# A transformer block on eight cores: the next pair's input read once in the second down stage, and one more tile with seven products for eight

**Profile.** One profiled execution on the slowest core, in us unless ns is written; L12 is line 12 of the kernel. 1 busy time (PEld: TensorE's weight loads), 2 busy tenths in 40 slices (PEclk: granted clock), 3 DMA queues, 4 the chain that ended last, 5 costly groups with the idle time before them and its releaser, 6 DMA issues.

```text
span 2484.4 us, 37770 instructions; the slowest of 8 cores (2464.8 to 2484.4 us)
## 1 busy us (share of the span) xinstructions
PE 2397.7 (97%) x13915; PEld 1336.3 (54%) x13915; DVE 1287.5 (52%) x2002; ACT 650.4 (26%) x1248; POOL 210.5 (8%) x363
## 2 busy tenths in 40 slices
PE   5999999999999999999999999999999999999995
PEld 2444444444444446788864444444444444488885
DVE  3456537455454544437645553664454554454655
ACT  3323334222222221321113333431222222211111
POOL 0000000000000000002111100000000000000121
PEclk8999999999999999999999999999999999999998
DMA  8979868989998996647988534797444444344784
GB/s 216 176 103 137 167 224 171 186 125 134 134 131 130 132 134 184 241 159 214 276 189 130 99 84 170 220 189 137 88 90 91 87 85 85 87 168 148 238 201 120
DMA packets 76086, 377.54 MB, mean 152 GB/s; under 512 B 8320, under 2 KB 10624, under 8 KB 46592
## 3 DMA queue, kind: packets, MB, share of 16 engines
q0 software_dynamic: 52720, 310.93, 62.9%
q1 hardware_dynamic: 23184, 64.19, 7.9%
HBM read 512.44 MB, written 65.01 MB: 232 GB/s over the span
## 4 chain that ended last, share of the span: by engine, by line
PE 92%; DMA 4%; DVE 2%; issue 1%; ACT 1%; SPq 0%; POOL 0%; DVEq 0%; ACTq 0%; POOLq 0%
PE bank L409 89%; DMA unit<-wd_bf 2%; DMA unit<-wst_gu 1%; DMA F<-xt 1%; PE bank L614 1%; DVE XG L444 1%; PE bank L449 1%; PE bank L886 1%; DMA unit<-wst_in 0%; ACT tt L438 0%; DVE F L441 0%; DVE unit L441 0%; PE bank L401 0%; DVE tt L441 0%; SPq L505 0%
## 5 line engine op out<-in xcount | busy, mean ns | idle before, releaser
L409 PE MATMUL bank<-XG,unit 128*128 128x512 bf16 (+1 forms) x8000 | 1719.4, 376 | 8.6 <-DMA unit<-wst_in 3.5
L409 PEld LDWEIGHTS bank<-XG,unit 128*128 128x128 bf16 x8000 | 783.3, 98 | 924.8 <-issue 21.6
L409 PE MATMUL bank<-F,unit 128*128 128x256 bf16 (+1 forms) x4224 | 509.5, 281 | 22.3 <-DMA unit<-wd_bf 14.4
L409 PEld LDWEIGHTS bank<-F,unit 128*128 128x128 bf16 x4224 | 415.1, 98 | 102.9 <-issue 24.8
L435 ACT ACTIVATE tt<-bank 128x512 f32<-128x512 f32 (+1 forms) x292 | 160.6, 550 | 604.3 <-PE bank L409 591.1
L441 DVE TENSOR_TENSOR bank<-bank,tt 128x512 f32<-128x512 f32 x152 | 106.4, 700 | 356.9 <-PE bank L409 356.9
L441 DVE TENSOR_TENSOR unit<-unit 128x1024 bf16<-128x1024 bf16 x360 | 234.6, 686 | 10.0 <-PE bank L409 2.1
L441 DVE TENSOR_TENSOR tt<-tt 128x512 f32<-128x512 f32 (+1 forms) x151 | 104.3, 692 | 135.7 <-ACT tt L438 111.7
L441 DVE TENSOR_TENSOR F<-bank,tt 128x512 bf16<-128x512 f32 (+1 forms) x146 | 98.6, 676 | 120.4 <-PE bank L409 99.5
L441 DVE TENSOR_TENSOR tt<-bank,tt 128x512 f32<-128x512 f32 (+1 forms) x108 | 66.1, 612 | 156.4 <-PE bank L409 156.4
L357 POOL DMA_DIRECT2D unit<-wst_gu x100 | 52.9, 529 | 1016.8 <-PE bank L409 913.7
(11 more groups left out here) (90 smaller groups left out, 1229.6 us busy)
## 6 DMA issues: line engine op xcount, KB each, us to landing
unit<-wst_gu POOLq DMA_DIRECT2D x100, 1024.0 KB, 11.3
unit<-wd_bf POOLq DMA_DIRECT2D x64, 1024.0 KB, 7.2
unit<-wo_bf POOLq DMA_DIRECT2D x32, 1024.0 KB, 6.5
unit<-wst_in POOLq DMA_DIRECT2D x31, 1024.0 KB, 14.6
unit<-wd_bf POOLq DMA_DIRECT2D x32, 768.0 KB, 5.5
wd_bf<-wst_dn POOLq DMA_DIRECT2D x32, 704.0 KB, 16.8
F<-xt SPq DMA_DIRECT2D x24, 512.0 KB, 27.2
XG<-xt SPq DMA_DIRECT2D x24, 512.0 KB, 8.5
```

What stands on the lines that cost most here:

```text
L409: inst = e.matmul(out, lhsT=pairs[n][0], rhs=pairs[n][1], start=(start and n == 0), stop=(stop and n == nk - 1), skip_group_check=lax)
```

**Old kernel.**

| what | us |
|---|---|
| time, median of the runs | 2485.21 |
| profiled execution | 2485.9 |
| its span on the slowest core | 2484.4 |
| spans of the eight cores | 2464.8 to 2484.4 |
| TensorE busy | 2397.7 (97%) |
| VectorE busy | 1287.5 (52%) |
| ScalarE busy | 650.4 (26%) |
| mean granted clock of TensorE, slowest core | 0.987 |

**Reference program.**

```python
for l in range(DEPTH):
    h = rms_norm(x, ln_mix_pre[l])
    proj = jnp.einsum("bsd,de->bse", h, w_in[l])            # 2048 -> 4096
    gate_b, gate_c, u, v = jnp.split(proj, [...], axis=-1)  # 1024 each
    y_conv = gate_b * short_conv_causal(gate_c * u, conv_w[l])
    y_conv = rms_norm_plain(y_conv by heads of 128)
    pooled = multiscale_pool_causal(v)                      # windows 2, 4, 8, 16
    y_pool = rms_norm_plain(einsum(pooled, pool_w[l])) * pool_scale[l]
    mix_out = jnp.einsum("bse,ed->bsd", concat(y_conv, y_pool), w_out[l])
    x = x + rms_norm(mix_out, ln_mix_post[l])
    hf = rms_norm(x, ln_ffn_pre[l])
    g, up = hf @ w_gate[l], hf @ w_up[l]                    # 2048 -> 5632
    ff = (silu(g) * up) @ w_down[l]                         # 5632 -> 2048
    x = x + rms_norm(ff, ln_ffn_post[l])
```

**Patch.** The first down stage now also sends 32 of 44 blocks through seven products; `nS` is 2 everywhere, and the branches for 1 are gone. In the first step of a tile the plain products come after the first two products instead of before.

Before, the next pair's x was loaded in the first down stage for squares and sums (32 chunks) and again in the second for the scaled operand `x * gain * factor`. Now it is loaded once, in the second down stage: each chunk is squared, and `x * gain` is written as the operand by ScalarE; the factor of each token is made from the sums (`nx_factor`) and multiplied in after the input projection, in the second pair's mixing as it already was in the first pair's. `side2` is a second place for side work in a step. The adds of the first tile's result to the output are spread over six steps instead of four.

```diff
-                if p == 0:
-                    OP("dve", ... in0=cu[:, 2:2 + TT], in1=Tt[2 + par][:], op=ALU.mult)
+                OP("dve", ... in0=cu[:, 2:2 + TT], in1=Tt[2 + par][:], op=ALU.mult)
...
-                if p == 0:
-                    OP("dve", ... out=y, in0=y, in1=Tt[par][:], op=ALU.mult)
+                OP("dve", ... out=y, in0=y, in1=Tt[par][:], op=ALU.mult)
...
-                if p == 0:
-                    OP("dve", ... out=vb[:, 16:16 + TT], in0=banks[bv.i][:], in1=Tt[par][:], op=ALU.mult)
-                else:
-                    ACOPY(vb[:, 16:16 + TT], banks[bv.i][:], [bv], hv)
+                OP("dve", ... out=vb[:, 16:16 + TT], in0=banks[bv.i][:], in1=Tt[par][:], op=ALU.mult)
...
-                self.nS = 1 if (p, par) == (0, 0) else 2
+                self.nS = 2
...
-                if first:
-                    c, d = next_bank(), next_bank()
...
-                        u2 = use_unit("dn")
-                        plain(d, slot_of[u2], 1, 1, True)
-                        plain(c, slot_of[u2], 0, 0, True)
                 a = next_bank()
                 prod(a, lambda u: (quad4(ss[u], 0), [("U", ss[u], 0)]), B(0, 0), True)
                 s1 = snap(0, a)
...
                     side(c2 - 1)
+                    more2 = lambda n=c2 - 1: side2(n)
+                c = next_bank()
+                prod(c, lambda u: (quad4(ss[u], 1), [("U", ss[u], 1)]), B(1, 0), True)
+                if first:
+                    d = next_bank()
+                    u2 = use_unit("dn")
+                    plain(d, slot_of[u2], 1, 1, True)
+                    plain(c, slot_of[u2], 0, 0, False)
                 b = next_bank()
                 prod(b, lambda u: SQ(u, 0), T(0), True)
                 s5 = snap(1, b)
...
                 tt(snv[1], banks[a.i][:, 0:HT], snv[1], ALU.add, [a, s5, h9], [s5])
+                if more2 is not None:
+                    more2()
...
                     if nxt is not None:
                         nxt.t12()
+                    side(7)
+                    side2(7)
                     close()
-                    side(7)
...
-                hooks[("m", 0)] = tl.rs3
+                def hk_m():
+                    tl.rs3()
+                    nxf(1)
+                    for par in range(2):
+                        hr2[par] = P.alloc("t", 2 + par)
+                        tt(Tt[2 + par][:], Tt[par][:], Tt[par][:], ALU.mult, [hr[par]], [hr2[par]])
+                hooks[("m", 0)] = hk_m
...
-            def nx_to(c2):
-                par = c2 // 4
-                for k, (v, keys) in enumerate(nx["bufs"], 4 * (c2 % 4)):
-                    stt(xg(par, k), v, C_G0 + k, Tt[par][:], keys + [rsp[2 + par]], [Kxg(par, k)])
+            SB4 = [("t", 4), ("t", 5), ("t", 6), ("F0", 40)]
+            def side_n(c2):
+                par = c2 // 4
+                if c2 == 4:
+                    nx_factor(0)
+                if c2 % 4 == 0:
+                    nx["acc"][par] = Acc(KC, par, (2, 3)[par] if par else 1)
+                a2 = nx["acc"][par]
                 for k, (v, keys) in enumerate(nx["bufs"], 4 * (c2 % 4)):
+                    a2.square(v, keys)
+                    P.op("act", lambda e, v=v, k=k: e.activation(out=xg(par, k), in_=v, func=AF.Copy, scale=cst(C_G0 + k)), ...)
+                    a2.add()
                 if c2 < 7:
                     m = 4 * (c2 + 1)
+                    nx["bufs"] = [load_chunk(2 + m // KC, m % KC + k, SB4[k]) for k in range(4)]
+            def nx_factor(par):
+                hr[par] = P.alloc("t", par)
+                nx["acc"][par].rsqrt(D, Tt[par], hr[par])
...
-            def side_d0(c2):
-                ...
-                if 1 <= c2 <= 4:
-                    for v, keys in nx["bufs"]:
-                        a2.square(v, keys)
-                        a2.add()
-                    if c2 < 4:
-                        nx["bufs"] = [load_chunk(2 + c2 // 2, 8 * (c2 % 2) + k, SB8[k]) for k in range(8)]
...
+            TE_ITEMS = [(0, 1, 12), (2, 3, 13), (4, 5, 14), (6, 7, 15), (8, 9), (10, 11)]
-                if c2 < 4:
-                    tl0.pair(4 * c2, 4 * c2 + 1)
-                    tl0.pair(4 * c2 + 2, 4 * c2 + 3)
+                if c2 < 6:
+                    for i in TE_ITEMS[c2]:
+                        tl0.item(i)
```

More of the change, by code:

```diff
@@ L151, in build_program @@
     sem_names = (list(ENGS) + [f"u{i}" for i in range(5)] + [f"xl{i}" for i in range(8)] + [f"xm{i}" for i in range(8)] + [f"xp{i}" for i in range(8)]
-                 + [f"xo{i}" for i in range(8)] + [f"o{i}" for i in range(16)] + ["ua0", "ua1", "ua2", "ua3", "oh6", "oh7", "oh8", "oh9", "oh10", "oh11", "oh12", "oh13", "oh14", "oh15", "misc", "pw", "xhl", "st4", "st5", "st6", "sX16", "sX18", "sX20", "sX22", "sX24", "sF040", "rs0", "rs1"]
+                 + [f"xo{i}" for i in range(8)] + [f"o{i}" for i in range(16)] + ["ua0", "ua1", "ua2", "ua3", "oh6", "oh7", "oh8", "oh9", "oh10", "oh11", "oh12", "oh13", "oh14", "oh15", "misc", "pw", "xhl", "st4", "st5", "st6", "rs2", "sF040", "rs0", "rs1"]
                  + [f"cv{i}" for i in range(4)])
@@ L661, in E @@
                    reads=hC + [bu], writes=hcu)
-                if p == 0:
-                    OP("dve", lambda e: e.tensor_tensor(out=cu[:, 2:2 + TT], in0=cu[:, 2:2 + TT], in1=Tt[2 + par][:], op=ALU.mult),
-                       reads=hcu + [hr2[par]], writes=hcu)
+                OP("dve", lambda e: e.tensor_tensor(out=cu[:, 2:2 + TT], in0=cu[:, 2:2 + TT], in1=Tt[2 + par][:], op=ALU.mult),
+                   reads=hcu + [hr2[par]], writes=hcu)
                 if t == 0:
@@ L690, in E @@
                    reads=hp + [bB], writes=hy)
-                if p == 0:
-                    OP("dve", lambda e: e.tensor_tensor(out=y, in0=y, in1=Tt[par][:], op=ALU.mult), reads=hy + [hr[par]], writes=hy)
+                OP("dve", lambda e: e.tensor_tensor(out=y, in0=y, in1=Tt[par][:], op=ALU.mult), reads=hy + [hr[par]], writes=hy)
                 q = next_sq()
@@ L700, in E @@
                 wwin = 2 << g
-                if p == 0:
-                    OP("dve", lambda e: e.tensor_tensor(out=vb[:, 16:16 + TT], in0=banks[bv.i][:], in1=Tt[par][:], op=ALU.mult),
-                       reads=[bv, hr[par]], writes=hv)
-                else:
-                    ACOPY(vb[:, 16:16 + TT], banks[bv.i][:], [bv], hv)
+                OP("dve", lambda e: e.tensor_tensor(out=vb[:, 16:16 + TT], in0=banks[bv.i][:], in1=Tt[par][:], op=ALU.mult),
+                   reads=[bv, hr[par]], writes=hv)
                 if t == 0:
@@ L1095, in __init__ @@
                 p = cur["p"]
-                self.par, self.h9, self.hs = par, h9, hs
+                self.par, self.h9 = par, h9
+                self.hs = hs if (p, par) != (0, 1) else None
                 self.F = (F0, F1)[par]
-                self.nS = 1 if (p, par) == (0, 0) else 2
+                self.nS = 2
                 self.tb = (F0, "F0", 16) if (p, par) == (0, 1) else (XG, "X", 0)
-                self.sb = ((XG, "X", 12), (F0, "F0", 8))[par]
+                self.sb = (F0, "F0", 8)
             def Tb(self, n):
@@ L1146, in quad4, with dn_tile @@
             return units[s][:, 1024 * n:1024 * n + 1024]
-        def dn_tile(cf, nxt, ss, side, apart=False):
+        def dn_tile(cf, nxt, ss, side, side2, apart=False):
             par, F, nS, h9 = cf.par, cf.F, cf.nS, cf.h9
@@ L1160, in prod @@
                              reads=kl + kr, ncols=HT, start=start and u == 0, lax=not (start and u == 0))
-            def plain_q(bank, s, e2, half, start):
-                mm_group(bank, lambda k: gq(s, e2, k), lambda k: F[:, 16 + k, half * HT:(half + 1) * HT], range(16),
-                         reads=[Kffa(par, 16 + k) for k in range(16)] + KU(s), ncols=HT, start=start, lax=not start)
             def plain(bank, s, e2, half, start):
@@ L1191, in dn_tile @@
                 first = c2 == 0
-                u1 = use_unit("dn") if nS == 1 else None
+                more2 = None
                 u2 = None
                 c, d = None, None
-                if first:
-                    c, d = next_bank(), next_bank()
[L1197 to L1200, removed]
-                        u2 = use_unit("dn")
-                        plain(d, slot_of[u2], 1, 1, True)
-                        plain(c, slot_of[u2], 0, 0, True)
                 a = next_bank()
@@ L1214, in dn_tile @@
                     side(c2 - 1)
-                if nS == 1 and not first:
+                    more2 = lambda n=c2 - 1: side2(n)
+                c = next_bank()
+                prod(c, lambda u: (quad4(ss[u], 1), [("U", ss[u], 1)]), B(1, 0), True)
+                if first:
                     d = next_bank()
[L1217 to L1221, removed]
+                    u2 = use_unit("dn")
+                    plain(d, slot_of[u2], 1, 1, True)
+                    plain(c, slot_of[u2], 0, 0, False)
                 b = next_bank()
@@ L1228, in dn_tile @@
```

(75 more changed lines are left out.)

**Predicted.** The prediction took TensorE, busy 97% of the span, to bound the kernel. Its terms, 6.9 + 7.9 - 1.5 - 2.5, took about 11 us from 2485, giving 2474 us, range 2464 to 2486.

**After the run.** The edit hardly moved the run time (-0.39%).

The changed kernel takes 2474.17 us against 2484.97 us before; the ratio is 0.9961, 95% interval 0.9946 to 0.9977, so about 10 us (0.4%) faster. Two of the six executions before (2605 and 2797 us) and one of the six after (2505 us) fell into a slower state; the ratio leaves them out (the medians without them are 2484.62 and 2473.85 us), and so do the medians given for the experiments. The profiled execution took 2478.24 us, its slowest core 2476.7 us.

A forecast was written before the change was run, and what follows sets the result against it.

The forecast's parts named there:

- 64 matmuls go, 6.9 us at 0.108 us each: First pair's first down tile: 64 of 1344 matmuls of 256 columns disappear, saving 6.9 us.
- The four waits for PSUM snapshots, 7.9 us, go with the squares: First pair's first down tile: TensorE's four snapshot waits, 7.9 us, should vanish once squares leave ScalarE's order there.
- The reading gives nothing else: First pair's first down tile: ending the reading of x was credited only with the 7.9 us of snapshot waits.
- The 4.9 us wait for the first weights: First pair's first down tile: TensorE's 4.9 us wait for the first down weights was expected to stay.
- The first tile fills 945 to 1096 us, 151 us, against 138 in the second pair: First down tile: 151 us in the first pair, TensorE busy 137.2; same work in the second pair 138, busy 136.4.
- 1 to 2 us back at the start of the first stage: First tile's start: two units' operand sums needed before the third product, costing 1 to 2 us.
- 2 to 3 us over the steps of the second: Second tile: squares, copies and adds replace scaled multiplies, weight sums queue behind; costs 2 to 3 us over eight steps.
- 33 us more of VectorE in the second pair's mixing cost nothing: Second pair's mixing: three more VectorE operations of 0.69 us per step, 33 us in all, costing no time.
- The strongest way to the other side: Second tile: late chunks of x hold ScalarE and VectorE; TensorE waits some 3 us in eight steps, 24 us; about 2498 us.

**Why the time came out as forecast, though two of its terms did not.**

The main cause of the outcome: with the squares of the next pair's x out of the first down stage and 64 fewer matmuls there, the first pair's two down stages became 21.0 us shorter (305.2 to 284.2 us, median of the cores); but reading x once, late, put its last four chunks ahead of the sums that open the second pair, and made one of these sums out of them, so that TensorE stands there 11.4 to 13.9 us on seven of eight cores. The net is the 10 us that were measured. The forecast was 2474 us in 2464 to 2486, and 2474.17 came out. That it fits so closely is luck: 14.8 us of gain less 4 us of cost were forecast for the down stages, 21.0 came, and a loss of 11.0 us that was not in the sum took the surplus away.

- *64 matmuls go, 6.9 us at 0.108 us each.* Right by the traces: with 16 blocks put back in that stage alone, the down stages took 290.7 us instead of 284.2, 6.5 us more (medians of one execution each; the cores of that kernel spread from 287 to 292).
- *The four waits for PSUM snapshots, 7.9 us, go with the squares.* Right: in the kernel before they are 7.9 us on every core, and they are gone in the changed kernel and in the kernel with 16 blocks put back, which has all of the change but the products.
- *The reading gives nothing else.* Undersized: moving it out of the first stage gave 14.5 us, of which the waits are 7.9. Waits for down weights in the two stages fell too, from a median of 3.2 and 1.9 us per core before to 1.6 and 0 with the reading moved alone. And TensorE's clock no longer falls there: on the slowest core of the kernel before it was 0.91 in the window from 1040 to 1060 us, and 40 matmuls took 6.19 us behind the longest of the four waits and 4.53 us behind another (the lines below), 1.7 us; in the changed kernel the clock is 1.00 there. Some 1.4 us of the 14.5 are not accounted for. The 4.9 us wait for the first weights, said to stay, became 2.8 us on the slowest core after, but over the cores it is 0.6 to 5.1 us before and 0 to 3.2 after.
- *The first tile fills 945 to 1096 us, 151 us, against 138 in the second pair.* Misread, though the sum does not use it: on that core the stage's products run from 964.5 us to about 1123 us (counted on from the line at 1115.36), and the window begins with 15 us of gate and up and leaves out the last 27 us of the stage.
- *1 to 2 us back at the start of the first stage, 2 to 3 us over the steps of the second.* Both too dear: at the start the waits for operand sums went from 0.9 us to 0.9 to 1.6 us, and in the middle of the second stage (1105 to 1235 us) no core waits at all. ScalarE's extra work holds up no snapshot for which TensorE waits, and VectorE swapped four multiplies for four adds.
- *33 us more of VectorE in the second pair's mixing cost nothing.* Right: VectorE went from 58 to 72 us in 110 while TensorE ran 109.5 of 110, and on the one core that hardly waits as the mixing begins, the time from there to the end is 1214.2 us, against a median of 1215.2 before.
- *The end of the second stage was not priced.* This is the step that failed. The strongest way to the other side, chunks landing late and holding ScalarE and VectorE in their order, was the right mechanism, but it was spread over eight steps at 3 us each; it acts in one place. In seven steps the engines have the rest of a step to catch up. After the last one come the squares of the second tile's last outputs, the sum over them, and two matmuls of ones that TensorE meets two products into the mixing, one over these squares and one over those of the late x. The kernel before had neither link: the squares of x were summed in the first down stage, and the squares of the result (`close`) stood ahead of the last chunks. Its late chunks held up VectorE on three cores (9.1 us on the slowest, below, 5.8 and 1.4 on two others), but they fed only the operand of the pair's second tile, which TensorE reads two steps later; so it never waited.

TensorE in the first down stage of the kernel before, slowest core:

```profile
1052.18 6.19 PE L409 MATMUL bank<-F,unit 128*128 128x256 bf16 x40 [3.39 <-ACT tt L435]
...
1074.10 4.53 PE L409 MATMUL bank<-F,unit 128*128 128x256 bf16 x40 [1.75 <-ACT tt L435]
...
1115.36 1.04 PE L409 MATMUL bank<-XG,unit 128*128 128x256 bf16 x8
```

VectorE's waits for x in the kernel before, 1236 to 1300 us, slowest core:

```profile
DVE XG L444 <- DMA F<-xt: 5.9, 1, 5.9
...
DVE XG L444 <- DMA tt<-xt: 3.2, 1, 3.2
```

That this is the cause is shown by moving only the last chunks' work and the sum over it one and two mixing steps later: the wait vanishes and the kernel takes 2458.93 us (ratio 0.9902), 15 us less than the change as made. From the first matmul of the mixing to the end that kernel takes 1213.4 us instead of 1226.2, 12.8 us less, which is the wait and the slower clock behind it: the 64 matmuls that follow took 15.1 to 16.4 us on the seven cores that had waited and 13.98 us on the one that had not. The other 2 us of the 15 are not placed. Which of the two links alone would have been enough was not tried.

Why the chunks land late is shown only in part. Part of it is that they leave later: in the kernel before SyncE issued the last four some 12 us ahead of the mixing on every core, in the changed one some 9 us ahead, because the change places the reading later in a step. On the core that got its first three chunks soonest, in 8.3 to 8.7 us, TensorE still waited 1.6 us. The rest is the transfer: the first three chunks took 8.3 to 22.5 us in the changed kernel; in the one before they took 7.4 to 9.8 us on four cores and 10.7 to 18.0 on the other four. Holding back the 4 MB of later x (wait still 10.7 to 13.2 us) and the pool weights too (wait over 9 us on seven cores of eight) did not free them, which leaves the input weights. The Trainium skill, "DMA: Bandwidth & Descriptors", section "Issuing engines are not separate DMA queues", says that transfers issued by the scalar, sync or GpSimd engine run on the same 16 DMA engines and interleave. The traces agree: while the chunks, issued by SyncE, waited on the slowest core (1240 to 1264 us), the DMA engines were full: 73.2% of their time went to GpSimd's queue and 25.1% to SyncE's. Why that one core got its chunks so much sooner from the same sequence of issues stays open.

**What to carry to other kernels.**

When side work is moved from one stage to another, price the stage's last step apart from the others: what the last step leaves unfinished stands, on in-order engines, ahead of the sums with which the next stage opens. Ask of each load not only how long it takes but what is the first thing on the critical engine that stands behind its reader, and put late arrivals behind that thing, together with every sum that is made of them. And a sum that comes out right says little about its terms: here 21 us were won and 11 lost, where 11 net had been forecast from quite other terms.

**What the runs showed of the hardware.**

Standing still cost TensorE twice. On the slowest core of the changed kernel it idled from about 1255 to 1269 us, and the granted clock by windows of 10 us, from 1250 us on, was:

```profile
1250.00:1260.00 10.00, 5.23 (x25) 2.16 (x22) 1.38 (x2) 2.49 (x4) 0.00 (x0) 0.89 1.02 193
1260.00:1270.00 10.00, 0.85 (x3) 0.33 (x4) 3.46 (x5) 3.52 (x7) 0.00 (x0) 0.50 1.03 254
1270.00:1280.00 10.00, 9.95 (x36) 4.05 (x36) 4.42 (x7) 3.12 (x7) 0.00 (x0) 0.76 0.86 247
```

The clock fell to 0.50, the lower of its two levels (1.2 of 2.4 GHz), while the engine idled, and came back during the next stretch: the 64 matmuls behind the wait took 16.39 us, 2.4 us more than the 13.98 us of core 1, which had waited 1.6 us there and lost no clock.

A full DMA share says little about the rate: in the kernel with the 4 MB of later x held back it was 1.03 at 193 GB/s while weights and chunks were on their way (1240 to 1260 us) and 0.93 at 358 GB/s while only x was (1266 to 1276 us).
